# Encoder trunk with top-2 experts: each job's first six weight granules outside the ring, and both down granules of a small job's chunk in plain float32

### Which function is being tuned?

```python
D_MODEL, SEQ, D_FF, N_EXPERTS, TOP_K = 1024, 256, 3584, 8, 2

def swiglu(h, w_gate, w_up, w_down):
    return (jax.nn.silu(h @ w_gate) * (h @ w_up)) @ w_down

def moe_swiglu(h, w_router, e_gate, e_up, e_down):
    t = h.reshape(B * S, D)
    logits = (t @ w_router).astype(jnp.float32)
    top_vals, top_idx = lax.top_k(logits, TOP_K)
    top_w = jax.nn.softmax(top_vals, axis=-1)
    gates = jnp.sum(jax.nn.one_hot(top_idx, N_EXPERTS, dtype=jnp.float32) * top_w[..., None], axis=1)
    out = jnp.zeros_like(t)
    for e in range(N_EXPERTS):
        out = out + gates[:, e:e + 1] * swiglu(t, e_gate[e], e_up[e], e_down[e])
    return out.reshape(B, S, D)
```

### What does the change do?

Five places of one granule each are made out of other buffers: `probsT`, `posT`, the constants, and two halves of a new buffer `side` in which the gains and mixing weights now lie. They take granules 0 to 5 of each job (the sixth goes to the first of the five again). The remaining 36 granules of a job use the ring, whose order becomes two down, two up, two gate. In a small job's chunks, all but the last, both down granules are multiplied in plain float32 directly from `raw`, and neither is split. A down granule is read from DRAM as two rows next to each other per partition, with the transposes and folds of the activation reading every second column to match.

```diff
+NEAR, NSLOT = 6, 5
+LAPS = (JOBG - NEAR) // RAW
...
+        near_raw = [tflat, posT[:].rearrange("p a b -> p (a b)"), csb[:, P:P + GW], side[:, GW:2 * GW], side[:, 0:GW]]
...
+        def job_granule(n, i, extra=0):
+            if i < NEAR:
+                return near(i, n)
+            if isinstance(extra, int) and i + extra * 6 >= JOBG:
+                return near(i + extra * 6 - JOBG, n + 1)
+            return ring(moe_base + i, n * LAPS + moe_base // RAW - 1 + i // RAW + extra)
...
+            def job_start(n, w):
+                wg, wu, wd = w
+                base = n * JOBG + moe_base
+                for i, s in enumerate([up_gran(w_, j, h) for w_, j in ((wg, 0), (wu, 0), (wg, 1)) for h in range(2)]):
+                    if isinstance(n, int):
+                        if i == 0:
+                            sp.wait_ge(h_s, 20)
+                        if i == 4:
+                            sp.wait_ge(h_s, 24)
+                    elif i < NSLOT:
+                        sp.wait_ge(lo_ready, base - JOBG + (i if i else NSLOT) + 1)
+                    if i == NSLOT:
+                        sp.wait_ge(lo_ready, base + 1)
+                    load(near_raw[i % NSLOT], s, near_landed[i % NSLOT])
+                for i, s in enumerate(lap_srcs(w, 1) + [up_gran(wg, 2, 0), up_gran(wg, 2, 1)]):
+                    sp.wait_ge(lo_ready, base - RAW + i + 1)
+                    if i < 2 and not isinstance(n, int):
+                        sp.wait_ge(w_used, base - RAW + i + 1)
+                    put(i, s)
...
-                def down_full(j, first):
-
-                    pe.wait_ge(landed[0], (lap + j + 2) * 16)
-                    pe.wait_ge(mo.lo, (n7 + j) * 2 + 1)
+                def down_full(j, half, first):
+
+                    pe.wait_ge(landed[half], (lap + j + 2) * 16)
+                    pe.wait_ge(mo.lo, (n7 + j) * 2 + 2)
                     for b in range(2):
                         for c in range(2):
-                            m = mm(bank[4 + c][:], actf[:, b, :], raw[:, 0, (2 * b + c) * 512:(2 * b + c + 1) * 512],
-                                   first and b == 0, False)
+                            m = mm(bank[4 + c][:], actf[:, 2 * half + b, :],
+                                   raw[:, half, (2 * b + c) * 512:(2 * b + c + 1) * 512],
+                                   first and half == 0 and b == 0, False)
                     m.then_inc(w_used, 1)
...
-                    down_full(j, first)
-                    down_split(j, g + 3, 7, 1, False)
+                    down_full(j, 0, first)
+                    down_full(j, 1, first)
...
                 def chunk(j, middle=None):
                     act_full(j)
-                    sp_(7, j, 2)
-                    act_lo(j, 2)
-                    sp_(8, j)
+                    sp_(8, j, 3)
                     sp_(9, j)
```

More of the change, by code:

```diff
@@ L51 @@
 JOBG = 6 * JF
+NEAR, NSLOT = 6, 5
+LAPS = (JOBG - NEAR) // RAW
+PAD = 256
 C_ID = 0
@@ L100, in build_trunk @@
         posT = sb("posT", [P, 4, 2 * SEQ])
[L101 to L106, removed]
+        side = sb("side", [P, 2 * GW + 2 * HEAD])
+        fmixA = side[:, 0:2 * DF].rearrange("p (a n) -> p a n", a=2)
+        gain1 = side[:, 2 * DF:2 * DF + D]
+        gain2 = side[:, GW:GW + D]
+        fmixW = side[:, GW + D:GW + D + 4 * P].rearrange("p (c s) -> p c s", c=4)
+        qkgain = side[:, GW + D + 4 * P:GW + D + 4 * P + NH * HEAD].rearrange("p (h d) -> p h d", h=NH)
+        wr = side[:, 2 * GW:2 * GW + KD * NE].rearrange("p (k e) -> p k e", k=KD)
+        csb = sb("cst", [P, PAD + C_N])
+        cst = csb[:, PAD:PAD + C_N]
         sinks = sb("sinks", [P, NQ])
@@ L191, in build_trunk @@
                 .rearrange("p (t h d) -> p t h d", t=TT, h=NH) for i in range(4)]
-        ident = cst[:, C_ID:C_ID + P]
+        ident = csb[:, C_ID:C_ID + P]
         mask = cst[:, C_MASK:C_MASK + TT * SEQ]
@@ L208, in build_trunk @@
         landed = [sem(f"granule_landed{i}") for i in range(RAW)]
+        near_landed = [sem(f"near_granule_landed{i}") for i in range(NSLOT)]
         hi_ready, lo_ready, w_used = sem("w_hi_ready"), sem("w_lo_ready"), sem("w_used")
@@ L272, in build_trunk, with ring, dense_granule, near @@
         moe_base = 2 * MIXG + JOBG
-        assert moe_base % RAW == 0 and MIXG % SPL == 0 and JOBG % RAW == 0
+        assert moe_base % RAW == 0 and NEAR % RAW == 0 and MIXG % SPL == 0 and JOBG % RAW == 0
+        def ring(off, lap):
+            return raw[:, off % RAW, :], landed[off % RAW], (lap + 1) * 16
+        def dense_granule(i, extra=0):
+            return ring(dense_base + i, (dense_base + i) // RAW + extra)
+        def near(i, n):
+            s = i % NSLOT
+            return near_raw[s], near_landed[s], ((n + 1) if s else 2 * n + 1 + i // NSLOT) * 16
+        def job_granule(n, i, extra=0):
[4 more added lines that the diff above has]
+            return ring(moe_base + i, n * LAPS + moe_base // RAW - 1 + i // RAW + extra)
         @block.sync
@@ L278, in _ @@
             sp.dma_start(xs[:, 0, :], x[0, 0:P, :]).then_inc(in_x, 16)
-            sp.dma_start(cst[:, 0:P], consts[:, 0:P]).then_inc(in_id, 16)
+            sp.dma_start(ident, consts[:, 0:P]).then_inc(in_id, 16)
             def slot_free(g):
@@ L287, in used_raw, with load, put @@
                 sp.wait_ge(w_used, g - RAW + 1)
-            def put(slot, src):
-                dst = raw[:, slot, :]
+            def load(dst, src, done):
                 if len(src.shape) == 3:
                     dst = dst.rearrange("p (k f) -> p k f", k=src.shape[1])
-                sp.dma_start(dst, src).then_inc(landed[slot], 16)
+                sp.dma_start(dst, src).then_inc(done, 16)
+            def put(slot, src):
+                load(raw[:, slot, :], src, landed[slot])
             def mix(l):
@@ L313, in mix, with up_gran, down_gran, ffn @@
                         sp.dma_start(cst[:, P:C_N], consts[:, P:C_N]).then_inc(in_c, 16)
[L315 to L330, removed]
+            def up_gran(w, j, h):
+                return w[:, 4 * h:4 * h + 4, bass.ds(j * 512, 512)]
+            def down_gran(wd, j, h):
+                return wd[:, bass.ds(j * 2 + h, 1)].rearrange("p g k n -> p (g k) n")
+            def ffn(base, slot0, wg, wu, wd):
+                for i, s in enumerate([up_gran(wg, 0, 0), up_gran(wg, 0, 1), up_gran(wu, 0, 0), up_gran(wu, 0, 1)]):
+                    slot_free(base + i)
+                    put((slot0 + i) % RAW, s)
                 with sp.Fori(0, JF - 1) as j:
@@ L333, in ffn @@
                         slot_free(base + 4 + j * 6 + c)
-                        if packed and c == 2:
-                            used_raw(base + 4 + j * 6 + c)
-                        s = [up_gran(wg, j + 1, 0), up_gran(wg, j + 1, 1), down_gran(j, 0), down_gran(j, 1),
+                        s = [up_gran(wg, j + 1, 0), up_gran(wg, j + 1, 1), down_gran(wd, j, 0), down_gran(wd, j, 1),
                              up_gran(wu, j + 1, 0), up_gran(wu, j + 1, 1)][c]
@@ L340, in ffn @@
                     slot_free(base + JOBG - 2 + h)
-                    put((slot0 + JOBG - 2 + h) % RAW, down_gran(JF - 1, h))
+                    put((slot0 + JOBG - 2 + h) % RAW, down_gran(wd, JF - 1, h))
             mix(0)
-            for part in ("start", "rest"):
-                ffn(part, dense_base, dense_base, ffn_gate[0].rearrange("(k p) n -> p k n", p=P),
-                    ffn_up[0].rearrange("(k p) n -> p k n", p=P), ffn_down[0].rearrange("(k p) n -> p k n", p=P))
+            ffn(dense_base, dense_base, ffn_gate[0].rearrange("(k p) n -> p k n", p=P),
+                ffn_up[0].rearrange("(k p) n -> p k n", p=P),
+                ffn_down[0].rearrange("(g p k) n -> p g k n", p=P, k=2))
@@ L347, in _, with weights @@
             mix(1)
-            def job(part, n, e):
+            def weights(e):
                 w = [w_[0].rearrange("e (k p) n -> e p k n", p=P)[bass.ds(e, 1)].rearrange("e p k n -> (e p) k n")
-                     for w_ in (e_gate, e_up, e_down)]
-                ffn(part, n * JOBG + moe_base, moe_base, *w, packed=True)
+                     for w_ in (e_gate, e_up)]
+                return w + [e_down[0].rearrange("e (g p k) n -> e p g k n", p=P, k=2)[bass.ds(e, 1)]
+                            .rearrange("e p g k n -> (e p) g k n")]
@@ new lines, in lap_srcs @@
+            def lap_srcs(w, L):
+                wg, wu, wd = w
+                return [down_gran(wd, L - 1, 0), down_gran(wd, L - 1, 1), up_gran(wu, L, 0), up_gran(wu, L, 1)]
+            def job_start(n, w):
+                wg, wu, wd = w
+                base = n * JOBG + moe_base
[15 more added lines that the diff above has]
+                    put(i, s)
@@ new lines, in job_rest @@
+            def job_rest(n, w):
+                wg, wu, wd = w
+                base = n * JOBG + moe_base
+                with sp.Fori(0, LAPS - 2) as j:
```

(108 more changed lines are left out.)

6 lines of the change are left out of this document (2 added, 4 removed).

### What does the profiler show before the change?

One profiled execution on the slowest core, in us unless ns is written; L12 is line 12 of the kernel. 1 busy time (PEld: TensorE's weight loads), 2 busy tenths in 40 slices (PEclk: granted clock), 3 DMA queues, 4 the chain that ended last, 5 costly groups with the idle time before them and its releaser, 6 DMA issues.

```text
span 1562.9 us, 20075 instructions
## 1 busy us (share of the span) xinstructions
PE 1483.1 (95%) x6758; PEld 1150.9 (74%) x6759; DVE 1143.2 (73%) x930; ACT 971.7 (62%) x891; POOL 13.3 (1%) x26
## 2 busy tenths in 40 slices
PE   7899999999878999999999999999999999999998
PEld 5778888877766676777887887676677888666676
DVE  4764444545756778878887987877877987877877
ACT  4744333443636766766775776677676776767765
POOL 0010000000000000000000000000000000000000
PEclk9999999999979999999999999999999999999999
DMA  9376555543108999999998898999999998999997
GB/s 336 104 122 219 185 189 187 186 161 122 55 0 297 393 396 349 393 395 333 370 358 314 331 371 327 362 394 395 362 396 385 329 369 326 352 394 393 363 393 279
DMA packets 199536, 468.34 MB, mean 300 GB/s; under 512 B 7479, under 2 KB 9655, under 8 KB 199384
## 3 DMA queue, kind: packets, MB, share of 16 engines
q1 hardware_dynamic: 198384, 464.76, 80.7%
q0 software_dynamic: 1120, 3.25, 1.5%
q10 hardware_dynamic: 8, 0.00, 0.0%
HBM read 466.94 MB, written 1.05 MB: 299 GB/s over the span
## 4 chain that ended last, share of the span: by engine, by line
PE 61%; DVE 14%; DMA 10%; issue 7%; ACT 6%; SPq 0%; DVEq 0%; ACTq 0%
PE bank L439 60%; DVE wlo L1190 10%; DMA raw<-in_e_gate_dram 5%; ACT whi L889 5%; DMA raw<-in_e_down_dram 4%; DVE xs L1190 1%; PE bank L629 1%; DVE hT L1190 1%; DMA raw<-in_e_up_dram 1%; DMA raw<-in_w_in_dram 1%; DVE probs L1190 0%; SPq L293 0%; DVE actT L1190 0%; PE bank L462 0%; ACT hT L927 0%
## 5 line engine op out<-in xcount | busy, mean ns | idle before, releaser
L1190 DVE TENSOR_TENSOR wlo<-raw,whi 128x2048 fp32r<-128x2048 f32 (+1 forms) x405 | 919.1, 2284 | 273.1 <-ACT whi L889 270.1
L889 ACT ACTIVATE whi<-raw 128x2048 fp32r<-128x2048 f32 x403 | 766.7, 1914 | 307.0 <-PE bank L439 215.8
L439 PE MATMUL bank<-whi,hT 128*128 128x512 f32 (+1 forms) x2112 | 736.7, 400 | 45.1 <-DVE wlo L1190 32.9
L439 PE MATMUL bank<-wlo,hT 128*128 128x512 f32 (+1 forms) x1392 | 544.0, 391 | 0.0
L439 PEld LDWEIGHTS bank<-whi,hT 128*128 128x128 f32 x2112 | 400.5, 191 | 153.2 <-DVE wlo L1190 50.5
L439 PEld LDWEIGHTS bank<-wlo,hT 128*128 128x128 f32 x1392 | 265.3, 191 | 50.7 <-issue 2.1
L439 PE MATMUL bank<-whi,actT 128*128 128x512 f32 x752 | 265.4, 407 | 4.2 <-DVE actT L1190 4.0
L439 PE MATMUL bank<-wlo,actT 128*128 128x512 f32 x472 | 185.1, 392 | 0.0
L439 PEld LDWEIGHTS bank<-whi,actT 128*128 128x128 f32 x752 | 141.2, 188 | 51.7 <-DVE wlo L1190 12.3
L439 PE MATMUL bank<-raw,zs 128*128 128x512 f32 x288 | 129.4, 592 | 0.0
L439 PEld LDWEIGHTS bank<-wlo,actT 128*128 128x128 f32 x472 | 88.7, 188 | 23.1 <-issue 5.5
(11 more groups left out here) (152 smaller groups left out, 580.5 us busy)
## 6 DMA issues: line engine op xcount, KB each, us to landing
raw<-in_e_gate_dram SPq DMA_DIRECT2D x128, 1024.0 KB, 8.7
raw<-in_e_up_dram SPq DMA_DIRECT2D x126, 1024.0 KB, 9.6
raw<-in_e_down_dram SPq DMA_DIRECT2D x126, 1024.0 KB, 7.0
raw<-in_ffn_gate_dram SPq DMA_DIRECT2D x14, 1024.0 KB, 5.1
raw<-in_ffn_up_dram SPq DMA_DIRECT2D x14, 1024.0 KB, 5.0
raw<-in_ffn_down_dram SPq DMA_DIRECT2D x14, 1024.0 KB, 4.7
raw<-in_w_in_dram SPq DMA_DIRECT2D x9, 1024.0 KB, 5.3
raw<-in_w_out_dram SPq DMA_DIRECT2D x8, 1024.0 KB, 8.7
```

The costliest lines, as they stand in the source:

```text
L439: return nc.tensor.matmul(o, a, b, start=start, stop=stop)
L889: nc.scalar.activation(whi[:, off % SPL, :], raw[:, off % RAW, :], ACT.Copy).then_inc(hi_ready, count)
L1190: return nc.vector.tensor_tensor(o, a, b, op)
```

### What were the times without the change?

| | before |
|---|---|
| median of 3 runs | 1566.82 us |
| profiled execution, its time | 1564.98 us |
| its span in the profile | 1562.9 us |
| TensorE (PE) busy | 1483.1 us, 95% |
| VectorE (DVE) busy | 1143.2 us, 73% |
| ScalarE (ACT) busy | 971.7 us, 62% |
| DMA, mean over the span | 300 GB/s |
| chain that ended last | PE 61%, DVE 14%, DMA 10%, issue 7%, ACT 6% |

### What was expected?

The prediction took TensorE to bound the loop over nine expert jobs, the weight stream close behind. 1567 us plus 58 of added matmuls minus 22 of idle time gave 1603 us; it expected 1602, between 1584 and 1614.

### What happened to the run time?

Change in run time: +1.6%.

The changed kernel takes 1591.93 us (median of 4 runs, 1590.14 to 1596.53) against 1565.46 us before (4 runs): 26.5 us more, ratio 1.016 with a 95% interval of 1.013 to 1.019. Executions of one kernel fall into two groups by the granted clock over the span: of 19 of the kernel before, 12 with 0.991 to 0.993 took 1564 to 1568 us and 7 with 0.986 or 0.987 took 1573 to 1574 us, so a median of few runs also depends on how many of each it holds.

What follows compares the result with a forecast made beforehand.

Steps and rivals of the forecast that it cites:

- TensorE is the bound, with the weight stream close behind: Loop over nine expert jobs: TensorE busy 1048.9 of 1090 us; DMA share 1.01 in one small job's stretch.
- The second down granule costs 1.6 us of TensorE per chunk, 58 us in 36 chunks: Small jobs' chunks: four float32 matmuls at 3.44 us replace eight split ones at 1.84 us, adding 58 us.
- Some 22 us come back out of TensorE's idle time: Nine stretches: half of 41 us shown idle time, with gaps too short to be shown, goes.
- the gaps too short to be shown: TensorE waits the profile does not show, counted within the some 22 us expected back, without a size of their own.
- the jobs' ends: Where remaining idle time sits: activation, gathered tokens and last splits follow each other there and are not changed.
- one split fewer on ScalarE and VectorE: Each chunk: less splitting work, said to only fill TensorE idle time; no separate size given.
- the early places: Places for the next job's weights while the ring is full, said to only fill TensorE idle time; no separate size.
- The strongest way to the other side: Float32 matmuls at 3.04 against 2.24 us add 29 us, nearly all 41 idle close: 1555 us; faster given 0.07.

### Why was the prediction right in direction and 10 us too high?

**TensorE is the bound, with the weight stream close behind: right.** The prediction read this from a busy time of 1048.9 us in 1090 and a DMA share of 1.01 in a small job. After the change the chain that ended last is 86% TensorE, 61% before, and DMA's share of it fell from 10% to 0%. That the stream was as close as the prediction said is shown by a run of the changed kernel with one float32 matmul fewer per chunk: of 31 us less work only 18.2 us came off, and DMA was back in the chain with 12%.

**The second down granule costs 1.6 us of TensorE per chunk, 58 us in 36 chunks: right.** The prediction did not take the 3.04 us between the starts of the float32 group and the next matmul, but counted back from the following projection, 3.44 us for four float32 matmuls against 1.84 us for eight split ones. With four more of them per chunk the kernel took 126.7 us more, 3.5 us a chunk, and the trace showed 3.44 us. By the Trainium skill, "FP8 and Floating Point Precision", section TensorE Precision Notes, true FP32 goes through the array in four passes. The trace agrees roughly: 0.86 us a float32 matmul of 512 columns, 0.23 us an fp32r one, a ratio of 3.7.

**This is the main cause of the loss.** With both down granules in float32 and the ring left as it was, the kernel took 1596.09 us against 1566.97, 29 us more (26 where the granted clock was the same, 0.991 and above); with the new places alone it took 1560.48 us, about 6.5 us less. The two together give 26.5 us more. The trade itself is the loss: four plain matmuls replace eight split ones and take nearly twice as long, on the one engine that had no time to give, to free two that had.

**Some 22 us come back out of TensorE's idle time: the failed step, a term of the sum that was too small.** What came back is 56.5 - 26.5 = 30 us. The prediction took half of the 41 us of idle time that the profile shows, added next to nothing for the gaps too short to be shown, and left the rest to the jobs' ends. The shown half came out, though it was a guess: to the end of the kernel the idle time fell from 44.0 to 22.4 us, and inside the small jobs' chunks from 17.1 us to none, so that the rest does lie at the ends of the jobs and in the wide ones. What was too small is the gaps that are not shown. The thirty distances from chunk to chunk inside the small jobs should have grown by 30 x 1.58 = 47 us (four matmuls at 3.42 us for eight at 1.84) and grew by 22 (15.36 to 16.10 us in the mean), so 25 us of waits went there, 8 more than the 17.1 that the profile shows as idle; the other 5 of the 30 us came back outside these chunks. With 30 in place of 22, the sum of 1567 + 58 gives 1595 us; the measured 1591.93 us is 10 us under the predicted 1602 and inside the range of 1584 to 1614, and the last 3 us are 1.5 us less for the added matmuls and 1.5 us less in the median of before.

**Why it comes back: only half right.** The prediction named two sources, one split fewer on ScalarE and VectorE, and the early places. The first is worth nothing that can be seen. The kernel before with two more float32 matmuls per chunk and every split kept took 1596.18 us; with four more in place of the eight split ones, and so the split dropped, in the same ring, it took 1596.09 us. Where the granted clock was the same the first is 3.8 us longer, and its heavier load is worth 5. TensorE's idle time to the end is 26.1 us in the one and 27.3 in the other, and none inside the chunks in either. The idle time was TensorE waiting for weights that the stream, full at 377 to 380 GB/s over a job, had not brought. A chunk holds 14.5 us of work before the change and took 15.36 in the mean; with 16.1 us of work it covers that wait by itself, and the 44.0 MB of a job, now 119.9 us long, need only 367 GB/s. In other words, about half of the added matmuls ran in time that was lost anyway. The places are worth about 6.5 us while the stream is the bound. Beside the float32 granules they shorten the first job's wait, 1.8 us of idle time in the first stretch against 5.8 without them, but the times, 1591.93 against 1596.09 us, differ by about 1 us where the granted clock was the same (1590.9 and 1592.0), which the runs do not tell from nothing.

**The strongest way to the other side, faster by start-to-start prices and all idle time closed: refuted in both halves.** The price is 3.44 and not 3.04 us for four. Its second half was refuted too: half of the shown idle time went, 44.0 to 22.4 us, and not nearly all. What was nearer than the forecast is the sum, 30 us back, because it holds gaps that are not shown.

### What carries over to other kernels?

Moving work to the fullest engine in order to relieve others pays nothing for the relief; price it on the full engine first, and subtract only the waits that the longer stage then covers, counted chunk by chunk from start to start, since the idle time of a profile leaves out the shortest gaps. Where that engine is nearly matched by a stream, the first work added is partly hidden and the last is not. With the new places in all of them, the kernels took 1560.5 us with four float32 matmuls a chunk, 1573.7 with seven, 1591.9 with eight and 1718.6 with twelve: 26 us of matmuls (three float32 ones in place of eight split ones) cost 13, the next 31 cost 18, and the last 124 cost all of their length. More places for prefetch give a head start once, and no bandwidth: set a stream's floor by its mean over a whole stage, not by its best slice.

### What did the hardware show that was not expected?

The start of the matmul behind a float32 group is recorded before the group has drained. Four, eight and twelve float32 matmuls are followed after 3.04, 6.46 and 9.90 us by a first fp32r matmul and 0.63 us later by a second, while fp32r matmuls otherwise start 0.23 us apart. With twelve instead of eight both distances grow by the same 3.44 us, so each group is priced 0.4 us too low by the start of the first matmul behind it; the second one shows the whole.

The profiled execution of the changed kernel has 1594.7 us of span, where the others have 1588.3 to 1591.2 us. In a stretch of the second layer's token mixing, which computes the same in both kernels, its granted clock was 0.90 instead of 1.00 (in units of the full 2.4 GHz), a mean over time at 2.4 and at 1.2 GHz: from 390 to 400 us it was 0.71, from 400 to 410 us 0.77, and 1.00 in the 10 us ahead of them, in which TensorE was busy throughout. Before and after, the stretch and the longest piece of the chain in it:

```profile
370.00:440.00 70.00, 64.98 (x369) 53.17 (x368) 43.31 (x65) 36.51 (x81) 0.90 (x1) 1.00 0.18 61
```
```profile
391.32 10.17 PE bank L439 x64
```
```profile
370.00:440.00 70.00, 64.99 (x340) 53.15 (x339) 38.98 (x58) 35.17 (x78) 0.90 (x1) 0.90 0.17 59
```
```profile
391.75 15.12 PE bank L498 x64
```

The same 64 matmuls took 5 us longer. A kernel with only the second float32 granule, the one with the places alone and the one with a float32 matmul fewer showed 0.90 there too. This is most of what parts the two groups of executions; the groups are 6 to 8 us apart in all kernels that fell into both. What lowered the clock is open, as nothing was run on it. The main comparison stands in either group; the small ones, of a few us, hold only inside one.
